# Router logits by row tile, experts chosen two tiles at a time, and down weights in 8 KB runs

## What was changed

The change has seven parts, of which some depend on each other. The router's logits are made tile by tile, with the tokens' transposed activations stationary and the 36 router columns moving, so that tokens are on the output's rows and nothing is transposed back. PE's order around the last tile of the output projection is new: transposes and logits of tiles 0 to 2 are placed before and between the two halves of the last tile's projection. The choice of experts runs for tiles 0 and 1, then for tiles 2 and 3, and takes its top two over all 32 fine logits, those of other groups being pushed far down. The copies of the transposed embedding input (`pT`) go from DVE to ACT. The one-hot matrices start with chunks of two experts rather than four, and the later ones are spread over pairs 0 and 1. The gather waits for the read index alone. The down weights are loaded with two consecutive rows, 8 KB, to a partition rather than two single rows of 4 KB; the transposes of the hidden activations take every other column to match. Temporary areas and matmul banks move accordingly. The diff, cut; of `router_dve` only what takes its place is shown:

```diff
-        CHUNKS = ((0, 4), (4, 16), (16, 24), (24, 32))
+        CHUNKS = ((0, 2), (2, 4), (4, 12), (12, 20), (20, 28), (28, 32))
         sel_b = [v.bitcast(BF16).rearrange("p (t e s) -> p t e s", t=NT, s=CAP)
-                 for v in (aflat[:, 2 * D:2 * D + 512], aflat[:, 2 * D + 512:4 * D], area(16, 20), area(28, 32))]
+                 for v in (area(34, 35), area(35, 36), area(16, 20), area(28, 32), area(16, 20), area(28, 30))]
...
-                items.extend([(a["moe_w_down"][l, e].rearrange("(c p) n -> p c n", p=P), 2) for e in both])
+                items.extend([(a["moe_w_down"][l, e].rearrange("(p c) n -> p c n", p=P), 2) for e in both])
...
+            if u % 3 == 1:
+                for t in (0, 1, 2):
+                    square_act(act, chain, u, t)
+                for t in range(NT):
+                    if t == NT - 1:
+                        square_act(act, chain, u, t)
+                    act.wait_ge(xn_ready, NT * u + t + 1)
+                    act.dma_start(x_rows[P * t:P * (t + 1), :], xn[:, t, :]).then_inc(x_stored, 16)
+                    copy_aT_act(act, u, t)
+                return
...
+        def out_norm_dve(dve, chain, l):
+
+            u = 3 * l + 1
+            nc.vector.memset(cpad[:, :, :], NEG * 1e8)
+            for t in range(3):
+                out_dve(dve, l, t, 0)
+                out_dve(dve, l, t, 1)
+                xn_dve(dve, chain, u, t)
+            copy_aT_dve(dve, u, 0)
+            out_dve(dve, l, 3, 0)
+            copy_aT_dve(dve, u, 1)
+            copy_aT_dve(dve, u, 2)
+            route_dve(dve, chain, l, 0)
+            out_dve(dve, l, 3, 1)
+            xn_dve(dve, chain, u, 3)
+            copy_aT_dve(dve, u, 3)
+            route_dve(dve, chain, l, 1)
+
...
+        def out_last_pe(pe, l):
+
+            u = 3 * l + 1
+            turn_pe(pe, u, 0)
+            pe.wait_ge(h_ready, 3 * NT * l + (2, 1)[l])
+            out_part_pe(pe, l, 3, 0, 0, KC)
+            turn_pe(pe, u, 1)
+            turn_pe(pe, u, 2)
+            logits_pe(pe, l, 0)
+            logits_pe(pe, l, 1)
+            out_part_pe(pe, l, 3, 1, 0, KC)
+            logits_pe(pe, l, 2)
+            turn_pe(pe, u, 3)
+            logits_pe(pe, l, 3)
+
...
+        def logits_pe(pe, l, t):
+
+            wait_aT(pe, 3 * l + 1, t)
+            for c in range(KC):
+                last = pe.matmul(PS[:, LOGIT_BANK[l] + t // 2, 36 * t:36 * (t + 1)], aT[:, c, P * t:P * (t + 1)], wr[:, l, c, :],
+                                 start=(c == 0), stop=(c == KC - 1))
+            last.then_inc(logits_done, 1)
 
...
         def router_pe(pe, l):
-            u = 3 * l + 1
-            wait_aT(pe, u)
-
-            for c in range(KC // 2):
-                for b in range(2):
-                    last = pe.matmul(PS[CAP * b:CAP * b + 36, 0, :], wr[:, l, 4 * b + c, :], aT[:, 4 * b + c, :],
-                                     start=(c == 0), stop=(c == KC // 2 - 1))
-            last.then_inc(logits_done, 1)
             embed_pe(pe, l)
-            pe.wait_ge(lT_ready, 2 * (l + 1))
-            for b in range(2):
-                for t in range(NT):
-                    last = pe.transpose(PS[:, 4 + b, 36 * t:36 * (t + 1)],
-                                        lT[CAP * b:CAP * b + 36, P * t:P * (t + 1)],
-                                        ident[CAP * b:CAP * b + 36, CAP * b:CAP * b + 36])
-            last.then_inc(logits_turned, 1)
-
-            pe.wait_ge(chosen, l + 1)
+
+            pe.wait_ge(chosen, 2 * (l + 1))
             for t in range(NT + 1):
                 for s in range(min(t + 1, NT)):
-                    last = pe.matmul(PS[:, 1, 32 * t:32 * (t + 1)], (upper if s == t else ones_b)[:, :],
+                    last = pe.matmul(PS[:, 5, 32 * t:32 * (t + 1)], (upper if s == t else ones_b)[:, :],
                                      both_b[:, s, :], start=(s == 0), stop=(s == min(t, NT - 1)))
             last.then_inc(ranked, 1)
 
...
-        def router_dve(dve, chain, l):
...
+        def route_dve(dve, chain, l, b):
+
             v = nc.vector
+            tt = range(2 * b, 2 * b + 2)
+            ts = slice(2 * b, 2 * b + 2)
+            dve.wait_ge(logits_done, NT * l + 2 * b + 2)
+            raw = PS[:, LOGIT_BANK[l] + b, 0:36 * NT].rearrange("p (t e) -> p t e", t=NT)[:, ts, :]
+            bias = rbias[:, l, :].unsqueeze(1).to_broadcast([P, 2, 36])
+            chain.step(v.tensor_tensor(cpad[:, ts, 0:GROUPS], raw[:, :, 0:GROUPS], bias[:, :, 0:GROUPS], ALU.add))
+            chain.step(v.tensor_tensor(logit[:, ts, :], raw, bias, ALU.add))
+            chain.wait(behind=1)
+            for t in tt:
                 chain.step(v.max(top_c[:, t, :], cpad[:, t, :]))
             chain.wait()
+            for t in tt:
                 chain.step(v.max_index(idx_c[:, t, :], top_c[:, t, :], cpad[:, t, :]))
             chain.wait()
+            chain.link(v.tensor_copy(gid[:, ts], idx_c[:, ts, 0]))
+            chain.link(v.tensor_tensor(other[:, ts, :], iota[:, 0:GROUPS].unsqueeze(1).to_broadcast([P, 2, GROUPS]),
+                                       gid[:, ts].unsqueeze(2).to_broadcast([P, 2, GROUPS]), ALU.not_equal))
+
+            chain.link(v.scalar_tensor_tensor(
+                out=fine[:, ts, :].rearrange("p t (g e) -> p t g e", g=GROUPS),
+                in0=other[:, ts, :].unsqueeze(3).to_broadcast([P, 2, GROUPS, PER_GROUP]), scalar=NEG * 1e8,
+                in1=logit[:, ts, GROUPS:36].rearrange("p t (g e) -> p t g e", g=GROUPS), op0=ALU.mult, op1=ALU.add))
+            for t in tt:
+                chain.step(v.max(top_f[:, t, :], fine[:, t, :]))
             chain.wait()
+            for t in tt:
+                chain.step(v.max_index(idx_f[:, t, :], top_f[:, t, :], fine[:, t, :]))
             chain.wait()
+            chain.link(v.tensor_copy(eid[:, ts, :], idx_f[:, ts, 0:2]))
+            chain.link(v.tensor_tensor(one[:, ts, :, :],
+                                       iota[:, 0:32].unsqueeze(1).unsqueeze(1).to_broadcast([P, 2, 2, 32]),
+                                       eid[:, ts, :].unsqueeze(3).to_broadcast([P, 2, 2, 32]), ALU.is_equal))
+            v.tensor_tensor(both_b[:, ts, :], one[:, ts, 0, :], one[:, ts, 1, :], ALU.add).then_inc(chosen, 1)
+            chain.step(v.tensor_tensor(both[:, ts, :], one[:, ts, 0, :], one[:, ts, 1, :], ALU.add))
+            for t in tt:
+                chain.step(v.tensor_copy(token[:, t, :, 2:4], one[:, t, 1, :].rearrange("p (g e) -> p g e", e=2)))
+
+        def ranks_dve(dve, chain, l):
+
             chain.wait()
+            dve.wait_ge(ranked, l + 1)
+            ranks = PS[:, 5, 0:NT * 32].rearrange("p (t e) -> p t e", t=NT)
+            chain.link(nc.vector.scalar_tensor_tensor(out=rsel[:, :, :], in0=ranks, scalar=1.0, in1=both,
+                                                      op0=ALU.add, op1=ALU.mult))
+
+        def router_mid_dve(dve, chain, l):
+
+            v = nc.vector
+            chain.step(v.tensor_copy(rank, PS[:, 5, 0:NT * 32].rearrange("p (t e) -> p t e", t=NT)))
+            chain.link(v.tensor_reduce(mostf, PS[:, 5, NT * 32:NT * 32 + 32], AX.X, ALU.max))
+            v.tensor_copy(most[:, :], mostf).then_inc(most_ready, 1)
             chain.step(v.tensor_tensor(cexp, logit[:, :, 0:GROUPS], top_c[:, :, 0:1].to_broadcast([P, NT, GROUPS]),
                                        ALU.subtract))
             chain.link(v.tensor_tensor(e2, top_f[:, :, 1], top_f[:, :, 0], ALU.subtract))
             dve.sem_inc(r_exp, 1)
 
...
+            act.wait_ge(p_turned, l + 1)
+            for k in range(2):
+                nc.scalar.activation(pT[:, k, :], PS[:, 6 + k, :], ACT.Copy).then_inc(p_copied, 1)
...
+            v.scalar_tensor_tensor(out=x_row[:, g0:g1], in0=col[:, 1, :], scalar=1.0, in1=i, op0=ALU.mult,
+                                   op1=ALU.add).then_inc(ids_ready, 1)
             chain.link(v.scalar_tensor_tensor(out=i, in0=col[:, 1, :], scalar=1.0, in1=i, op0=ALU.mult, op1=ALU.add))
-            v.tensor_copy(x_row[:, g0:g1], i).then_inc(ids_ready, 1)
...
-            n = next(n for n, (e0, e1) in enumerate(CHUNKS) if 2 * g < e1)
-            pool.wait_ge(ids_ready, 3 * (len(CHUNKS) * l + n + 1))
+            pool.wait_ge(ids_ready, 3 * (len(CHUNKS) * l + chunk_of(g)) + 1)
...
-                last = pe.transpose(PS[:, 5, P * f:P * (f + 1)], hid[:, q, P * f:P * (f + 1)], ident[:, :])
+                last = pe.transpose(PS[:, 5, P * f:P * (f + 1)],
+                                    hid[:, q, :].rearrange("s (p c) -> s c p", c=2)[:, f, :], ident[:, :])
...
-                norm_dve(dve, chain, 3 * l + 1, lambda t: out_dve(dve, l, t))
-                router_dve(dve, chain, l)
+                out_norm_dve(dve, chain, l)
+                ranks_dve(dve, chain, l)
                 sel_dve(dve, l, 0)
                 ids_dve(dve, chain, l, 0)
                 sel_dve(dve, l, 1)
                 ids_dve(dve, chain, l, 1)
+                router_mid_dve(dve, chain, l)
```

(71 more changed lines are left out.)

74 lines of the change are left out of this document (23 added, 51 removed).

## The computation

```python
h = h + mix                                  # mix = concat(A, B) @ w_out
m = rmsnorm(h, norm_ffn[i]).reshape(B * S, D)
# hierarchical_moe(m, ...)
coarse = (x @ w_coarse).astype(jnp.float32) + b_coarse.astype(jnp.float32)   # 4 groups
g_idx = jnp.argmax(coarse, axis=-1)
fine_all = jnp.einsum('td,gde->tge', x, w_fine).astype(jnp.float32) + b_fine.astype(jnp.float32)
fine = jnp.take_along_axis(fine_all, g_idx[:, None, None], axis=1)[:, 0]     # 8 experts of the group
top_v, top_i = lax.top_k(fine, TOP_K)                                        # 2 of them
expert_id = g_idx[:, None] * EXPERTS_PER_GROUP + top_i
h = jax.nn.silu(jnp.einsum('td,edf->tef', x, w_gate)) * jnp.einsum('td,edf->tef', x, w_up)
h = h * combine.astype(h.dtype)[..., None]
return jnp.einsum('tef,efd->td', h, w_down)  # 32 experts, inner width 256
```

## Where the time went without the edit

| | |
|---|---|
| time, median of 3 | 1250.21 us (1250.1 to 1257.17) |
| time of the profiled execution | 1253.38 us |
| its span | 1251.6 us |
| mean granted clock of PE, share of full | 0.965 |
| busy: PE, DVE, ACT, POOL | 86%, 29%, 18%, 11% of the span |
| queue of the weight loads (q1) | 59512 packets, 247.80 MB |
| 64 loads each of gate, up, down, median time to landing | 23.9, 24.3, 24.4 us |

### One profiled run, no edit

One profiled execution on the slowest core, in us unless ns is written; L12 is line 12 of the kernel. 1 busy time (PEld: TensorE's weight loads), 2 busy tenths in 40 slices (PEclk: granted clock), 3 DMA queues, 4 the chain that ended last, 5 costly groups with the idle time before them and its releaser, 6 DMA issues.

```text
span 1251.6 us, 13878 instructions
## 1 busy us (share of the span) xinstructions
PE 1078.3 (86%) x5406; PEld 577.0 (46%) x5406; DVE 360.2 (29%) x758; ACT 224.4 (18%) x516; POOL 135.0 (11%) x152
## 2 busy tenths in 40 slices
PE   6999989997598887778998999999579877777798
PEld 3434457543355444443444644344345444444343
DVE  2032347314521111111432313332543111111242
ACT  4121033112000000001433122331200000000230
POOL 9110030000211111100000000100031110110000
PEclk9999999898799999999999999999879999999999
DMA  9821110005499999997813231600559999999611
GB/s 297 277 85 67 68 68 1 1 17 202 166 404 418 417 416 417 416 412 257 288 49 134 101 100 45 167 1 17 201 200 418 418 418 417 417 417 405 247 51 51
DMA packets 74264, 280.47 MB, mean 224 GB/s; under 512 B 11192, under 2 KB 14504, under 8 KB 56808
## 3 DMA queue, kind: packets, MB, share of 16 engines
q1 hardware_dynamic: 59512, 247.80, 51.1%
q0 software_dynamic: 10304, 17.86, 4.1%
q10 hardware_dynamic: 4400, 14.16, 3.0%
HBM read 272.37 MB, written 24.18 MB: 237 GB/s over the span
## 4 chain that ended last, share of the span: by engine, by line
PE 59%; DMA 15%; SPq 15%; DVE 5%; ACT 3%; issue 2%; ACTq 0%; POOLq 0%; DVEq 0%
SPq L1881 14%; PE psum_banks L601 11%; DMA ring<-in_moe_w_up_dram 10%; PE psum_banks L1743 9%; PE psum_banks L1448 7%; PE psum_banks L538 4%; PE psum_banks L967 4%; PE psum_banks L833 4%; PE psum_banks L1474 4%; PE psum_banks L825 3%; PE psum_banks L844 2%; DMA ring<-in_moe_w_down_dram 2%; PE psum_banks L513 1%; PE psum_banks L317 1%; DMA y_rows<-work,y_row 1%
## 5 line engine op out<-in xcount | busy, mean ns | idle before, releaser
L1448 PE MATMUL psum_banks<-ring,work 128*64 128x256 f32 x2048 | 245.4, 396 | 66.4 <-DMA ring<-in_moe_w_up_dram 45.7
L1448 PEld LDWEIGHTS psum_banks<-ring,work 128*64 128x64 f32 x2048 | 169.5, 143 | 152.9 <-issue 99.8
L601 PE MATMUL psum_banks<-ring,aT 128*128 128x512 f32 x320 | 138.3, 593 | 0.9 <-DMA ring<-in_even_w_in_dram 0.9
L1474 PE MATMUL psum_banks<-ring,work 128*64 128x512 f32 x512 | 116.9, 597 | 9.2 <-DMA ring<-in_moe_w_down_dram 5.6
L1743 PE MATMUL psum_banks<-ring,aT 128*128 128x512 f32 x256 | 113.0, 600 | 2.9 <-ACT aT L434 2.9
L1410 POOL DMA_INDIRECT aT<-x_rows,x_row x32 | 41.3, 1291 | 507.0 <-PE psum_banks L1399 251.6
L601 PEld LDWEIGHTS psum_banks<-ring,aT 128*128 128x128 f32 x320 | 60.4, 190 | 76.1 <-issue 76.1
L1491 DVE TENSOR_TENSOR work<-work,psum_banks 128x256 f32<-128x256 f32 x32 | 13.5, 421 | 274.4 <-ACT work L1510 274.4
L1510 ACT ACTIVATE work<-psum_banks 128x256 f32<-128x256 f32 x32 | 12.3, 384 | 365.3 <-PE psum_banks L1448 365.3
L1743 PEld LDWEIGHTS psum_banks<-ring,aT 128*128 128x128 f32 x256 | 48.6, 192 | 61.8 <-issue 61.8
L1474 PEld LDWEIGHTS psum_banks<-ring,work 128*64 128x64 f32 x512 | 37.4, 136 | 68.2 <-issue 56.4
(11 more groups left out here) (287 smaller groups left out, 1042.9 us busy)
## 6 DMA issues: line engine op xcount, KB each, us to landing
ring<-in_moe_w_gate_dram SPq DMA_DIRECT2D x64, 1024.0 KB, 23.9
ring<-in_moe_w_up_dram SPq DMA_DIRECT2D x64, 1024.0 KB, 24.3
ring<-in_moe_w_down_dram SPq DMA_DIRECT2D x64, 1024.0 KB, 24.4
ring<-in_even_w_in_dram SPq DMA_DIRECT2D x10, 1024.0 KB, 18.2
ring<-in_ple_w_gate_dram SPq DMA_DIRECT2D x8, 1024.0 KB, 19.0
work<-y_rows ACTq DMA_DIRECT2D x8, 1024.0 KB, 4.8
ring<-in_odd_w_in_dram SPq DMA_DIRECT2D x7, 1024.0 KB, 11.8
ring<-in_even_w_out_dram SPq DMA_DIRECT2D x4, 1024.0 KB, 11.6
```

The costliest lines, as they stand in the source:

```text
L601: last = pe.matmul(PS[:, m % 4, :], aT[:, c, P * t:P * (t + 1)], slot(n0 + 2 * b + c // 4, 4)[:, c % 4, :], start=(c == 0), stop=(c == KC ...
L1448: last = pe.matmul(PS[CAP * e:CAP * (e + 1), 4, FE * part:FE * (part + 1)], xT[:, q, c, CAP * e:CAP * (e + 1)], slot(ns[2 * part + e], KC) ...
L1474: last = pe.matmul(PS[CAP * e:CAP * (e + 1), 6 + n, :], hidT[:, q, f, CAP * e:CAP * (e + 1)], slot(ns[4 + e], 2)[:, f, HALF * n:HALF * (n ...
```

## On the chip

Change in run time: -0.56%.

| | before | after |
|---|---|---|
| time, median of 20 | 1255.03 us (1250.10 to 1261.21) | 1248.15 us (1243.33 to 1254.93) |
| ratio | 1 | 0.9944, 95% interval 0.9930 to 0.9958 |
| profiled execution | 1253.38 us, span 1251.6 us | 1245.78 us, span 1244.0 us |
| packets of the weight queue q1 | 59512 | 51320 |

The kernel became 7.0 us faster (5.3 to 8.8), a little over half of the 13 us that the prediction's sum gave. The time before is now 1255.03 us over twenty runs, 4.8 us more than the median of three, 1250.21 us, that stood beside the profile before; single runs of the same kernel scatter over 11 us.

A forecast was written before the change was run, and what follows sets the result against it. The prediction took the experts' stage as bound by weight loading at 417 GB/s. Earlier start (5 us layer 0, 2 us layer 1) plus faster stream (6 us) summed to 13 us: 1237 us, range 1226 to 1249.

The forecast's parts named there:

- The base: Whole kernel: the time before, 1250.21 us (median of three runs), from which the 13 us sum was taken to reach 1237 us.
- The stage's limit: Experts' stage: bound by weight loading, DMA engines full at 417 GB/s; its end moves with first slot release and streaming rate.
- The stream: Experts' weight loads: at 20 ns fixed cost per packet, 8 KB down packets save 2.5%, 6 us a layer; 6 us counted in all.
- The halving: Experts' weight loads: only half the stream saving counted, 6 us in all, as 417 GB/s may be a ceiling for bytes.
- The start: Output projection to first pair's gather: issued earlier, saving 5 us in layer 0 and 2 us in layer 1.
- In front of the last output matmul: Output projection: 24 transposes (4.3 us) and logits of tiles 0 and 1 (3.2 us) add 7.5 us.
- Behind it: Last output matmul to gather: last tile's norm to copies 6.5 us, its logits 1.5 us, logits to gather 6.5 us.
- Its base in layer 0: Layer 0 before the change: the gather is issued 26.9 us after the last output matmul; in layer 1, 24.2 us.
- a smaller first chunk: Logits to gather: one of the reasons this stretch falls from 13.7 to about 6.5 us; no size of its own.
- The way to no gain: PE, DVE, ACT hand-offs and last row store queued behind four weight loads eat the earlier start; stream stays 417 GB/s: 1254 us.

## Afterwards

### Why the prediction was right in its direction and nearly twice too large

**The main cause of the measured gain.** The experts' stage is bound by the loading of its weights: over 60 us of it the DMA engines are busy all the time while PE works for 48 us. The change did two things to that stream. It let it start earlier: the first gate weights that reuse a slot of the ring (below: the reload) were loaded 3.3 us earlier in layer 0 and 3.1 us in layer 1, against the kernel with the long runs alone, that is the kernel before with only the down weights changed to 8 KB runs. And it made the stream 1% faster, 421 for 417 GB/s, worth 1.9 and 1.5 us. Each part alone brings something: with the long runs alone the kernel took 1251.24 us (ratio 0.9951), with the router part alone, everything but that, 1248.72 us (0.9954), with both 1248.15 us (0.9944, 7.0 us). The time from the output projection to the last down product, both layers, falls by 3.0, 4.8 and 7.8 us in the traces, one of each kernel. The timed runs alone don't settle how the gain splits: the two parts alone gained 6.2 and 5.8 us, both together 7.0.

**The base.** Of the 11 us between the predicted 1237 and the measured 1248.15 us, 4.8 lie in the time that the sum was taken from: 1250.21 us, a median of three runs, where twenty gave 1255.03. The other 6 us are the sum, 13 us forecast and 7.0 measured.

**The stage's limit: right.** The prediction took the stage to be full of weight loads at 417 GB/s, its end set by start and rate. When, in the kernel after, the logits of tiles 0 and 1 were moved behind the last half of the output projection, the reload came 0.9 and 2.5 us earlier, the end 1.2 and 2.2 us earlier, and the kernel took 1244.39 us (ratio 0.9894 to the kernel before).

**The stream: right in mechanism, too large. This is the first step that failed.** The prediction fitted a fixed cost of 20 ns a packet from 340 GB/s for runs of 2 KB and 409 GB/s for the mix of 4 and 8 KB, both scaled to a full DMA share, got 2.5% and 12 us, and counted half, 6 us. (The two rates give 24 ns, and the 2.5% goes with that.) The 340 was not a rate of 2 KB runs. It came from a window of 20 us that moved 313 GB/s; in its second half 1072 of 2211 packets were under 512 B and the rate was 239 GB/s, in its first half, nearly all 2 KB runs, it was 386. That half against 417 GB/s gives 9.5 ns. With down runs of 8, 4 and 2 KB in the experts' stage itself the stream moved at 421, 417 and 408 GB/s, which is 9 to 10 ns a packet. The term measured 3.4 us. The halving, for a ceiling of bytes, stood for something else and came near the right size by luck, still 2.6 us too high. The Trainium skill, "DMA: Bandwidth & Descriptors", section "Where 436 GB/s comes from", puts the ceiling of the SBUF ports at 435.2 GB/s. The trace agrees in that 421 is the most that the long windows reach; an estimate from that page leaves 3% for any further lengthening of runs. The same section of the Trainium skill has the HBM side bind such loads at about 358 GB/s; here one core alone loaded from HBM at 421, and the measurement decides.

**The start: nearly the right sum, from wrong terms. The size of the step behind the last matmul was missed.** The prediction had the gather of the first pair's rows issued 5 us earlier in layer 0 and 2 us in layer 1, as work goes in front of the last output matmul and less is left behind it. Against an execution of the old code without a low clock in this stretch (the one with the long runs alone) it was 2.0 us in layer 0 and 0.2 us in layer 1.

- In front of the last output matmul it foresaw 7.5 us more. It was 6.2 us in layer 0, where the 24 transposes took 2.6 us and not 4.3 and the two tiles' logits 3.5 us and not 3.2, and 7.9 us in layer 1, where the last half projection ran 1.7 us longer (8.66 against 6.96 us).
- Behind it, it foresaw 14.5 us: 6.5 to the last tile's copies, 1.5 for its logits, 6.5 from there to the gather. It was 16.1 us in both layers: 6.0, 3.6 and 6.5 in layer 0. The logits were the miss, 3.64 us and not 1.5: two tiles had just taken 3.50 us in front of the last half, at full clock, and the last tile was done after PE had waited 2 us for the normalised tile and 1.2 us for the copies, with a granted clock of 0.50 (the lower of PE's two levels, 1.2 GHz) in the window over it.
- Its base in layer 0, 26.9 us from last matmul to gather, held 2.6 us that another execution of the same code doesn't show, where it is 24.3 us; 1.9 of them are the router's logits, 5.58 us at a mean granted clock of 0.65 against 3.65 us at 1.00. The other layer's 24.2 us stood beside it as a warning.

What was not in the sum is that the gather itself became 2.3 and 2.6 us shorter, 4.09 and 3.53 us against 6.35 and 6.12 us in the kernel with the long runs alone. In the kernel before, the POOL instruction that issues it took 3.47 us, because DVE was at that time making a one-hot matrix for twelve experts in 3.36 us; beside a matrix of 0.69 us it took 1.24 us. With only that matrix made long again in the kernel after it took 3.38 us beside 2.83 us. The instruction ended 1.02 us after DVE's all three times in layer 0, and 0.93 to 0.94 us after it in layer 1. The Trainium skill, "SBUF — State Buffer", section "Who interferes with whom", says that a DVE instruction with two SBUF inputs contends with a GpSimd instruction that reads SBUF, and that this contention is an exclusive lock. Here both inputs of the matrix are in SBUF and the gather reads its list of rows from there, and the trace agrees. So the short matrices, which the prediction counted only as a smaller first chunk, gave most of the earlier start: with them alone, on the old router, the reload came 3.1 and 3.6 us earlier. That the first pair started 4.2 and 2.8 us earlier, 7 us in all as forecast, is luck. And the timed runs don't show these matrices' worth: the kernel after with the second matrix long again took 1247.87 us, no more than the kernel after, and the old router with short ones 1254.68 us, no less than the kernel before.

**What came back: not foreseen.** The prediction let the end move by all that the start moves. That holds only if the ring's slots come free in time. The four gate and up slots of the first pair feed the stream for 10 us. With short matrices on the old router, three lists of token rows made in that pair put the release of its down slots 13.3 us behind that of its first gate slot; from 12 to 16 us behind it the DMA engines then moved 232 and 151 GB/s, where the kernel before, with 10.6 us between the two, moved 315 and 384. The stretch from reload to end grew by 1.9 and 2.7 us, and the kernel took 1254.68 us, ratio 1.0001: most of the earlier start was lost. In the change, two lists are made in pair 0 and two in pair 1, the down slots come free after 12.1 us in layer 0 (the down product took 4.58 us at a mean granted clock of 0.78, not 3.65) and after 10.6 us in layer 1, and most of the start is kept. What the 12.1 us cost is not shown: layer 0's stretch was 239.0 us, against 237.7 us at 10.6 with the long runs alone, but 238.7 us at 10.7 in the kernel after with two tiles' logits moved.

**The way to no gain** that the prediction named, waits between engines in the new order and a late store of rows, did not come about: the gather never waited for the store on the chain of waits.

What stays open: why, with the router part alone, the stretch from reload to end is 0.8 us longer than before in both layers even with the down slots at 10.6 us; why the kernel with a long second matrix is as fast in the timed runs as the kernel after, while its trace gives it 1.6 us more; and so which piece of the router part, the short matrices or the new order, carries its timed gain.

### What to carry to other kernels

When a stage is bound by a stream through a ring, a change ahead of it is worth what it moves the first slot's release, and only as long as the next slots follow before the stream has used up the first: look at both. Fit a cost per packet within one stage, by changing the run length there; before a window's rate is taken for that of one kind of load, look at which packets fill it. Where POOL issues an indirect transfer on the critical path, look at what DVE runs at that moment, and keep long instructions with two inputs in SBUF off it. Take the base of a forecast from more than three runs when single runs scatter by more than the gain.

### What was unexpected of the hardware

- An indirect gather's instruction on POOL took 3.47, 3.38 and 1.24 us beside DVE instructions of 3.36, 2.83 and 0.69 us, in layer 0, each time ending 1.02 us after DVE.
- PE was busy for all of a 4 us window and had a granted clock of 0.50 (1.2 GHz) in it (logits with 36 moving columns, after a stretch of 512-column matmuls at full clock). Being busy did not keep the clock up here.
- A change of the run length from 4 to 8 KB in a third of the bytes still moved a saturated stream, from 417 to 421 GB/s: 9 to 10 ns for each packet, down to runs of 2 KB.
